# HGRN2 samples: one-hot keys by VectorE from PSUM, and the states' decay shared by ScalarE and GpSimd

## The chip, the cores and the metric

The kernel runs on the 8 NeuronCores of one Trainium2 chip; every core runs the same program on its own part of the data. The time is that of the slowest core, in device microseconds (us). TensorE multiplies matrices into PSUM; VectorE, ScalarE and GpSimd work element by element (GpSimd in SBUF only); SyncE and GpSimd start transfers between HBM and SBUF. Each engine takes its instructions strictly in program order and waits on semaphores that other engines raise.

## The reference

One inference step of a two-layer recurrent decoder, for a prompt (one sequence of 2048 tokens for each core) and for samples (16 sequences for each core, one token each). The change is in layer 1, HGRN2, for the samples alone. Cut to what matters:

```python
def layer_c(h, p, s_c, lb, norm_w, w_in, c_norm_w, w_out, ple_w, ple_g):
    u = rmsnorm(h, norm_w) @ w_in
    q, fx, v, gate = jnp.split(u, [HK_C, 2 * HK_C, 2 * HK_C + D_C], axis=-1)
    g = jnp.logaddexp(jnp.log(lb), jnp.log1p(-lb) + jax.nn.log_sigmoid(fx))
    k = (1.0 - lb) * jax.nn.sigmoid(-fx)
    o, new_c = hgrn2_scan(q * DK_C ** -0.5, k, v, g, s_c)      # 16 heads, 128 x 128 states
    ...
# for one token the scan is, for each sample b and head:
#   S[b] = exp(g[b])[:, None] * S[b] + outer(k[b], v[b])
#   o[b] = q[b] @ S[b]
```

So for each of 16 heads, the 16 samples' states of 128 x 128 float32 are decayed (each of the 128 rows by its own factor), given a rank-one update, stored, and multiplied by q.

## The kernel before

The prompt is worked through in two passes of 1024 tokens; the samples' HGRN2 heads ride along in the second pass (`ps == 1`). Layer 1 loops over the 16 heads, and `head_order` writes one order for all engines: every step has a place (head number plus the figure in `HEAD`), and each engine issues its part of the steps in the order of these places. All heads share one buffer for the samples' states, `hs_S` (128 x 16 x 128 float32), so a head's states are loaded after those of the head before are stored.

The prompt's steps of a head h: "g", "f", "q" are the projections (line 675, 16 matmuls of 512 columns each), "v0"/"v1" the values of two heads (L1146), "ln" the logarithm and the running sum on VectorE, "exp" three exponentials on ScalarE (the last two are L1624 and L1626) and two products on VectorE, q (L2124) and k (L2129); "A" the transposes of k (L1165) and the scores (L1173), "kv", "S" and "o" the states and outputs, "hn" the squares' sum and on ScalarE its logarithm and power (L1659, L1664, L1668), and "fin" the normed output on VectorE: `c_rs` times the gate (L2169) and `mixT` (L2178, L2180). "fin" of head h-1 stands just before "A" of head h, and the transposes of "A" take the PSUM pair that `mixT` reads (group O), so on TensorE L1165 waits for L2180. The gate's SiLU on ScalarE is step "g" of the next head (L1571, with a table load ahead of it).

The samples' steps of a head h in pass 1:

- "fs": sample projections; "hk": k of 16 samples is transposed (L1214) and VectorE copies it as bfloat16 to `hs_ktm` (L2119).
- "hl" on GpSimd: `hs_lm[b, b', :] = k[b] * (b == b')`, a 16 x 2048 table of one-hot keys (L2262); then the decay of the states in two halves of eight samples, u = 0 and 1 (L2267), each after its half has landed and after ScalarE has made the factors `hs_eg` (L1620).
- "hkv": for each half, TensorE makes eight outer products (L1223) into a PSUM pair, and VectorE adds them to `hs_S` (L2143). The second half's pair is the one from which ScalarE reads the gate of the next head, so on TensorE the second L1223 waits for L1571. L1165 of the same head stands behind it.
- "hc": ScalarE casts `hs_S` into `hs_lm` (L1637); "ho": q times state (L1232).
- SyncE: loads of the halves (L2348), each after the store of the same half of the head before has landed and after that head's cast; then stores (L2355), each after its addition.

GpSimd also starts the weight loads (L2229), in order with its products: weights of a pair of heads are started once TensorE has let their places go.

## Time and profile before

| | |
|---|---|
| time, median of 3 runs | 2313.03 us (2305.1 to 2314.24) |
| the profiled execution's own time | 2313.82 us |
| its span, slowest core (core 5) | 2312.5 us |
| spans of the cores 0 to 7 | 2296.5, 2282.4, 2278.5, 2295.5, 2291.9, 2312.5, 2307.6, 2297.5 us |
| busy, share of the span | PE 72%, DVE 58%, ACT 48%, POOL 18% |
| chain that ended last | PE 48%, DVE 22%, issue 13%, ACT 11%, DMA 5%, POOL 1% |

The second pass of layer 1 is the stretch from about 1655 to 2200 us on core 5. The page names engines PE (TensorE), DVE (VectorE), ACT (ScalarE), POOL (GpSimd) and SP (SyncE); a row of a timeline is one instruction or a few equal ones in a row, and what stands in brackets is how long the engine was idle before it and what it waited for. On other cores the same head comes some microseconds earlier or later.

### The profile page before, as it was taken

How to read it: one execution, taken by the hardware profiler on the slowest of the kernel's cores; microseconds unless marked ns; L12 is line 12 of the kernel's file. 1: busy time of each engine (PE TensorE's matmuls, PEld its weight loads, DVE VectorE, ACT ScalarE, POOL GpSimd, SP SyncE). 2: the span in 40 equal slices, each digit the busy share in tenths (PEclk: the TensorE clock that was granted, in tenths of full speed). 3: DMA queues.
4: the chain of work that ended last, by engine and by line, in shares of the span. 5: the costliest groups of instructions: out<-in, count | busy, mean ns of one | idle time of the engine just before them, and what ended most of it. 6: DMA issues, size and time to landing. Idle time of an engine off the chain costs nothing.

```text
span 2312.5 us, 31291 instructions; the slowest of 8 cores (2278.5 to 2312.5 us)
## 1 busy us (share of the span) xinstructions
PE 1655.7 (72%) x10650; PEld 889.5 (38%) x10650; DVE 1350.9 (58%) x1984; ACT 1105.4 (48%) x1536; POOL 418.1 (18%) x297
## 2 busy tenths in 40 slices
PE   5978576677766668767779866667777776877487
PEld 3434232333433334443434333333444443444244
DVE  4445477734777746663445458754577774577545
ACT  3766445533555425452448735543455552455313
POOL 1000000001455434420000000000233332223100
PEclk8999786888888879888899987779899897989599
DMA  9141420055565468434504141023466446543522
GB/s 174 11 63 19 73 28 1 7 67 65 81 92 92 69 79 105 91 78 119 95 33 64 28 82 19 1 46 46 57 120 114 91 86 94 99 99 75 118 51 84
DMA packets 230864, 162.90 MB, mean 70 GB/s; under 512 B 8547, under 2 KB 222863, under 8 KB 230646
## 3 DMA queue, kind: packets, MB, share of 16 engines
q0 software_dynamic: 114448, 80.26, 27.1%
q1 hardware_dynamic: 116262, 80.66, 13.6%
q8 instruction: 89, 1.46, 0.3%
q14 instruction: 65, 0.53, 0.1%
HBM read 205.65 MB, written 35.82 MB: 104 GB/s over the span
## 4 chain that ended last, share of the span: by engine, by line
PE 48%; DVE 22%; issue 13%; ACT 11%; DMA 5%; DVEq 1%; POOL 1%; ACTq 0%; SPq 0%; POOLq 0%
PE pb L675 15%; PE pb L974 6%; PE pb L845 5%; PE pb L1017 5%; PE pb L1146 3%; PE pb L922 3%; DVE c_rs L2169 2%; DVE c_U L2155 2%; DVE c_B L2102 2%; DVE c_kt L2129 2%; PE pb L789 1%; DVE mixT L2180 1%; DMA wb<-c_w_in 1%; PE pb L815 1%; PE pb L1165 1%
## 5 line engine op out<-in xcount | busy, mean ns | idle before, releaser
L675 PE MATMUL pb<-xnT,wb 128*128 128x512 bf16 x2432 | 601.8, 404 | 23.8 <-ACT xbcT L1372 6.7
L675 PEld LDWEIGHTS pb<-xnT,wb 128*128 128x128 bf16 x2432 | 246.2, 104 | 334.7 <-issue 101.7
L845 PE MATMUL pb<-mixT,wb 128*128 128x512 bf16 x512 | 131.9, 417 | 43.6 <-DVE mixT L1863 20.5
L1146 PE MATMUL pb<-wb,xnT 128*128 128x256 bf16 x1024 | 124.5, 283 | 42.2 <-DMA wb<-c_w_in 28.7
L974 PE MATMUL pb<-mixT,wb 128*128 128x512 bf16 x512 | 131.9, 421 | 17.8 <-DVE mixT L2180 10.7
L1146 PEld LDWEIGHTS pb<-wb,xnT 128*128 128x128 bf16 x1024 | 102.6, 101 | 62.2 <-issue 43.8
L1017 PE MATMUL pb<-xnT,wb 128*128 128x512 bf16 x512 | 125.2, 389 | 1.6 <-DVE hT L1887 1.6
L1165 PE MATMUL pb<-identB,c_kt 128*128 128x128 bf16 x256 | 29.6, 287 | 130.4 <-DVE mixT L2180 121.8
L1887 DVE TENSOR_TENSOR hT<-hT,pb 128x1024 f32<-128x1024 f32 x32 | 39.1, 1221 | 117.7 <-PE pb L974 117.7
L2124 DVE SCALAR_TENSOR_TENSOR c_q<-c_q,c_B 128x1024 bf16<-128x1024 bf16 x32 | 74.3, 2322 | 54.6 <-ACT c_B L1624 54.6
L1870 DVE TENSOR_TENSOR hT<-hT,pb 128x1024 f32<-128x1024 f32 x32 | 39.0, 1219 | 114.4 <-PE pb L845 114.4
L2262 POOL TENSOR_TENSOR hs_lm<-hs_ktm,hs_oh 16x2048 bf16<-16x2048 bf16 x16 | 57.6, 3597 | 229.0 <-DVE hs_ktm L2119 229.0
L1988 DVE TENSOR_TENSOR plesg<-plesg,pb 128x512 f32<-128x512 f32 x64 | 44.0, 688 | 91.2 <-ACT plesg L1533 87.8
L1632 ACT COPY c_ktm<-pb 128x1024 bf16<-128x1024 bf16 x32 | 32.4, 1012 | 135.5 <-PE pb L1165 135.5
L845 PEld LDWEIGHTS pb<-mixT,wb 128*128 128x128 bf16 x512 | 52.7, 106 | 113.9 <-issue 68.8
L2229 POOL DMA_DIRECT2D wb<-c_w_in x64 | 57.3, 902 | 212.1 <-PE pb L664 157.4
L1613 ACT CAST vtm<-pb 128x1024 bf16<-128x1024 f32 x32 | 32.4, 1012 | 131.7 <-PE pb L1146 131.7
L2229 POOL DMA_DIRECT2D wb<-ple_gate x8 | 7.1, 892 | 468.9 <-PE pb L922 282.0
L2155 DVE SCALAR_TENSOR_TENSOR c_U<-c_U,c_sce,pb 128x128 f32<-128x128 f32 x224 | 77.7, 347 | 23.7 <-DVE c_U L2155 0.5
L974 PEld LDWEIGHTS pb<-mixT,wb 128*128 128x128 bf16 x512 | 54.0, 107 | 90.6 <-issue 44.8
L1533 ACT ACTIVATE plesg<-pb 128x512 f32<-128x512 f32 x64 | 38.1, 597 | 104.3 <-PE pb L1017 104.2
L2229 POOL DMA_DIRECT2D wb<-ab_w_in x18 | 15.8, 886 | 384.2 <-PE pb L664 225.1
(334 smaller groups left out, 3671.4 us busy)
## 6 DMA issues: line engine op xcount, KB each, us to landing
wb<-c_w_in POOLq DMA_DIRECT2D x64, 512.0 KB, 14.4
wb<-ab_w_in POOLq DMA_DIRECT2D x18, 1024.0 KB, 14.8
hs_S<-sc SPq DMA_DIRECT2D x32, 512.0 KB, 5.5
cs<-hs_S SPq DMA_DIRECT2D x32, 512.0 KB, 4.7
xin<-xp SPq DMA_DIRECT2D x4, 2048.0 KB, 14.3
wb<-ab_w_out POOLq DMA_DIRECT2D x8, 1024.0 KB, 9.6
wb<-ple_gate POOLq DMA_DIRECT2D x8, 1024.0 KB, 9.8
s_S<-sbs SPq DMA_DIRECT2D x32, 256.0 KB, 3.1
```

The source lines that it names most:

```text
L675: i = T.matmul(pb[:, 512 * u:512 * u + 512], lhsT=wt[:, kc, fcol:fcol + 128], rhs=xnT[:, kc, 512 * u:512 * u + 512], start=kc == 0, stop=k ...
L845: i = T.matmul(pb[:, t0:t0 + 512], lhsT=w[:, k, (c % 4) * 128:(c % 4) * 128 + 128], rhs=mixT[:, slots[k], t0:t0 + 512], start=k == 0, stop ...
L922: i = T.matmul(pb[:, 512 * gg:512 * gg + 512], lhsT=xnT[:, kc, cs], rhs=wz[:, kc, :], start=kc == 0, stop=kc == 7)
L974: i = T.matmul(pb[:, 512 * c:512 * c + 512], lhsT=w[:, k, f0:f0 + 128], rhs=mixT[:, slot(k), 512 * u:512 * u + 512], start=k == 0, stop=k ...
L1017: i = T.matmul(pb, lhsT=weight(key)[:, kc, (c % 4) * 128:(c % 4 + 1) * 128], rhs=xnT[:, kc, 512 * u:512 * u + 512], start=kc == 0, stop=kc ...
L1146: i = T.matmul(pb[:, j * 256:(j + 1) * 256], lhsT=xnT[:, kc, t0:t0 + 128], rhs=wv[:, kc, :], start=kc == 0, stop=kc == 7)
L1165: i = T.transpose(pv[:, j * 128:(j + 1) * 128], c_kt[s][:, j * 128:(j + 1) * 128], identB[:])
L2102: V.tensor_tensor_scan(out=c_B[s][:], data0=onesF[:, 0:1].to_broadcast([128, TH]), data1=c_g[s][:, 0:TH], initial=0.0, op0=ALU.mult, op1=A ...
L2124: V.scalar_tensor_tensor(out=c_q[s][:], in0=c_q[s][:], scalar=QSCALE, in1=c_B[s][:], op0=ALU.mult, op1=ALU.mult).then_inc(*d_q.up(ps, h))
L2155: V.scalar_tensor_tensor(out=c_U[:, j, :], in0=c_U[:, j - 1, :] if j else Sc[:, h, :], scalar=c_sce[s][:, j:j + 1], in1=pb[:, j * 128:(j + ...
L2229: G.dma_start(out=weight(key), in_=src).then_inc(*w_in[PLACES[done][0]].up(key))
L2262: G.tensor_tensor(out=hs_lm[0:16], in0=hs_ktm[:].unsqueeze(1).to_broadcast([16, 16, 128]), in1=hs_oh[:].unsqueeze(2).to_broadcast([16, 16, ...
```

## The change

The one-hot keys are no longer made by GpSimd out of a bfloat16 copy, but by VectorE straight from the PSUM result of the transpose, in step "hk"; the copy and the tile `hs_ktm` go. The decay of the second eight samples' states is done by ScalarE in a new step "hd" with place 0.97, as eight instructions, one for each sample, each with a column of `hs_eg` as its scale. GpSimd keeps the decay of the first eight.

```diff
-HEAD = {..., "exp": 0.75, "hkv": 1.05, ...}
+HEAD = {..., "exp": 0.75, "hd": 0.97, "hkv": 1.05, ...}
...
# memory
-        hs_ktm = r.take("hs_ktm", [16, 128], BF16)
...
# TensorE, "hkv"
-                        pe.wait_ge(*l_hs.at("lm", h))
+                        pe.wait_ge(*d_hs.at("k", h))
...
# ScalarE
                             if h > 1:
-                                act.wait_ge(*l_hs.at("S", h - 2, 1))
+                                act.wait_ge(*l_hs.at("S", h - 2))
...
+                    elif st == "hd":
+                        act.wait_ge(*hS_in[1].at(h))
+                        act.wait_ge(*a_hs.at("eg", h))
+                        for b in range(8):
+                            A.activation(out=hs_S[:, 8 + b, :], in_=hs_S[:, 8 + b, :], func=AF.Copy, scale=hs_eg[s][:, 8 + b:9 + b]).then_inc(*a_hs.up("d", h, b))
...
# VectorE, "hk"
                         dve.wait_ge(*p_hs.at("k", h))
                         if h > 0:
-                            dve.wait_ge(*l_hs.at("lm", h - 1))
+                            dve.wait_ge(*p_hs.at("o", h - 1))
+                        dve.wait_ge(*d_hs.at("k", "oh"))
                         pb = bank.of("hk", h)
-                        V.tensor_copy(out=hs_ktm[:], in_=pb[0:16, 0:128]).then_inc(*d_hs.up("k", h))
+                        V.tensor_tensor(out=hs_lm[0:16], in0=pb[0:16, 0:128].unsqueeze(1).to_broadcast([16, 16, 128]), in1=hs_oh[:].unsqueeze(2).to_broadcast([16, 16, 128]),
+                                        op=ALU.mult).then_inc(*d_hs.up("k", h))
...
# VectorE, "hkv"
-                            dve.wait_ge(*l_hs.at("S", h, u))
+                            dve.wait_ge(*(a_hs.at("d", h, 7) if u else l_hs.at("S", h)))
...
# GpSimd, "hl"
-                    pool.wait_ge(*d_hs.at("k", "oh"))
-                    pool.wait_ge(*d_hs.at("k", h))
-                    if h > 0:
-                        pool.wait_ge(*p_hs.at("o", h - 1))
-                    G.tensor_tensor(out=hs_lm[0:16], in0=hs_ktm[:].unsqueeze(1).to_broadcast([16, 16, 128]), in1=hs_oh[:].unsqueeze(2).to_broadcast([16, 16, 128]),
-                                    op=ALU.mult).then_inc(*l_hs.up("lm", h))
                     pool.wait_ge(*a_hs.at("eg", h))
-                    for u in range(2):
-                        pool.wait_ge(*hS_in[u].at(h))
-                        G.tensor_tensor(out=hs_S[:, 8 * u:8 * u + 8, :], in0=hs_S[:, 8 * u:8 * u + 8, :],
-                                        in1=hs_eg[h % 2][:, 8 * u:8 * u + 8].unsqueeze(2).to_broadcast([128, 8, 128]), op=ALU.mult).then_inc(*l_hs.up("S", h, u))
+                    pool.wait_ge(*hS_in[0].at(h))
+                    G.tensor_tensor(out=hs_S[:, 0:8, :], in0=hs_S[:, 0:8, :], in1=hs_eg[h % 2][:, 0:8].unsqueeze(2).to_broadcast([128, 8, 128]),
+                                    op=ALU.mult).then_inc(*l_hs.up("S", h))
```

What moves on each engine (names end in numbers of buffers; the changed kernel's line numbers are up to six higher). ScalarE, head 4, behind the exponentials, before:

```order
L1659 ACTIVATE c_rs<-pb 128x1024 [waits p_hn,d_cm]
L1664 ACTIVATE c_rs<-pb 128x16 [waits p_hn]
L1668 ACTIVATE c_rs<-c_rs 128x1040 [waits a_hn]
L1571 ACTIVATE c_sgate_166<-pb 128x1024 [waits p_g]
L1632 COPY c_ktm<-pb 128x1024 [waits p_kt,p_kv]
L1637 CAST hs_lm<-hs_S 128x1024 [waits d_hs] x2
```

and in the changed kernel:

```order
L1663 ACTIVATE c_rs<-pb 128x1024 [waits p_hn,d_cm]
L1668 ACTIVATE c_rs<-pb 128x16 [waits p_hn]
L1672 ACTIVATE c_rs<-c_rs 128x1040 [waits a_hn]
L1637 ACTIVATE hs_S<-hs_S,hs_eg_176 128x128 [waits hS_in1,a_hs]
L1637 ACTIVATE hs_S<-hs_S,hs_eg_176 128x128 x7
L1570 ACTIVATE c_sgate_166<-pb 128x1024 [waits p_g]
L1631 COPY c_ktm<-pb 128x1024 [waits p_kt,p_kv]
L1641 CAST hs_lm<-hs_S 128x1024 [waits d_hs] x2
```

Between the power of head 3's norm (L1668, now L1672) and the gate of the next head (L1571, now L1570) stand eight new instructions, and the first waits for the load of the second half (`hS_in1`) and for the factors (`a_hs`).

GpSimd, heads 3 and 4 (the rows L2267 are the decay, L2262 the one-hot keys, L2229 a weight load), before:

```order
L2262 TENSOR_TENSOR hs_lm<-hs_ktm,hs_oh 16x2048 [waits d_hs,p_hs]
L2267 TENSOR_TENSOR hs_S<-hs_S,hs_eg_178 128x1024 [waits a_hs,hS_in0]
L2267 TENSOR_TENSOR hs_S<-hs_S,hs_eg_178 128x1024 [waits hS_in1]
L2262 TENSOR_TENSOR hs_lm<-hs_ktm,hs_oh 16x2048 [waits d_hs,p_hs]
L2267 TENSOR_TENSOR hs_S<-hs_S,hs_eg_177 128x1024 [waits a_hs,hS_in0]
L2267 TENSOR_TENSOR hs_S<-hs_S,hs_eg_177 128x1024 [waits hS_in1]
L2229 DMA wb<-c_w_in 128x8x256 [waits p_v]
```

and in the changed kernel (L2266 the decay, L2235 a weight load):

```order
L2266 TENSOR_TENSOR hs_S<-hs_S,hs_eg_177 128x1024 [waits a_hs,hS_in0]
L2266 TENSOR_TENSOR hs_S<-hs_S,hs_eg_176 128x1024 [waits a_hs,hS_in0]
L2235 DMA wb<-c_w_in 128x8x256 [waits p_v]
L2235 DMA wb<-c_w_in 128x8x256 [waits p_f]
L2235 DMA wb<-c_w_in 128x8x256
```

Of three products for each head one is left, and it no longer waits for VectorE.

VectorE, from the factors' differences of an even head to the score mask, before:

```order
L2113 TENSOR_TENSOR c_sc_150<-c_mid_149 128x9 [waits d_sc]
L2094 CAST hs_vs_153<-pb 16x256 [waits p_v]
L2119 CAST hs_ktm<-pb 16x128 [waits p_hs]
L2124 SCALAR_TENSOR_TENSOR c_q_147<-c_q_147,c_B_146 128x1024 [waits a_e1,a_q]
L2129 TENSOR_TENSOR c_kt_148<-c_sg_144,c_g_145 128x1024 [waits a_em,d_k]
L2169 SCALAR_TENSOR_TENSOR c_rs<-c_rs,vt,c_sgate_164 128x1040 [waits a_rs]
L2178 TENSOR_TENSOR mixT<-c_rs,hs_o_182 128x16 [waits d_f1,a_hs]
L2180 TENSOR_TENSOR mixT<-c_rs,pb 128x1024
L2143 TENSOR_TENSOR hs_S<-hs_S,pb 128x1024 [waits l_hs,p_hs] x2
```

and in the changed kernel:

```order
L2117 TENSOR_TENSOR c_sc_150<-c_mid_149 128x9 [waits d_sc]
L2098 CAST hs_vs_153<-pb 16x256 [waits p_v]
L2124 TENSOR_TENSOR hs_lm<-pb,hs_oh 16x2048 [waits p_hs]
L2130 SCALAR_TENSOR_TENSOR c_q_147<-c_q_147,c_B_146 128x1024 [waits a_e1,a_q]
L2135 TENSOR_TENSOR c_kt_148<-c_sg_144,c_g_145 128x1024 [waits a_em,d_k]
L2175 SCALAR_TENSOR_TENSOR c_rs<-c_rs,vt,c_sgate_164 128x1040 [waits a_rs]
L2184 TENSOR_TENSOR mixT<-c_rs,hs_o_181 128x16 [waits d_f1,a_hs]
L2186 TENSOR_TENSOR mixT<-c_rs,pb 128x1024
L2149 TENSOR_TENSOR hs_S<-hs_S,pb 128x1024 [waits l_hs,p_hs]
L2149 TENSOR_TENSOR hs_S<-hs_S,pb 128x1024 [waits a_hs,p_hs]
```

The product L2124 stands where the copy L2119 stood, ahead of q and k; the second addition to `hs_S` now waits for ScalarE (`a_hs`) where it waited for GpSimd (`l_hs`).

## Rows read from the trace of the kernel before

**Rows 1.** The cores: span from first to last instruction, mean granted TensorE clock.

```profile
core 5: 2312.5 us, clock 0.859
core 6: 2307.6 us, clock 0.857
```

**Rows 2.** Waits of TensorE, core 5, 1655 to 2185 us: total, times, longest.

```profile
PE pb L1165 <- DVE mixT L2180: 39.9, 12, 4.2
PE pb L1223 <- ACT c_sgate L1571: 31.1, 15, 2.2
```

**Rows 3.** Timeline of core 5, head 4: start us, duration us, instruction, [idle before].

```profile
1774.19 3.60 POOL L2262 TENSOR_TENSOR hs_lm<-hs_ktm,hs_oh 16x2048 bf16<-16x2048 bf16 x1 [17.25 <-DVE hs_ktm L2119]
...
1775.52 0.21 ACT L1620 ACTIVATE hs_eg<-c_g 128x16 f32<-128x16 f32 x1
...
1776.95 1.96 DVE L2124 SCALAR_TENSOR_TENSOR c_q<-c_q,c_B 128x1024 bf16<-128x1024 bf16 x1 [2.97 <-ACT c_B L1624]
1777.75 5.75 POOL L2267 TENSOR_TENSOR hs_S<-hs_S,hs_eg 128x1024 f32<-128x1024 f32 x2
...
1778.83 2.92 DVE L2129 TENSOR_TENSOR c_kt<-c_sg,c_g 128x1024 bf16<-128x1024 f32 x1
1779.00 1.07 ACT L1668 ACTIVATE c_rs<-c_rs 128x1040 f32<-128x1040 f32 x1
...
1780.09 1.28 ACT L1571 ACT_TABLE_LOAD   x1
...
1781.67 2.93 DVE L2169 SCALAR_TENSOR_TENSOR c_rs<-c_rs,vt,c_sgate 128x1040 f32<-128x1040 f32 x1
...
1782.55 0.60 PE L1223 MATMUL pb<-hs_vs,hs_lm 16*128 16x128 bf16 x8 [2.16 <-ACT c_sgate L1571]
...
1786.50 1.01 PE L1165 MATMUL pb<-identB,c_kt 128*128 128x128 bf16 x8 [3.35 <-DVE mixT L2180]
```

**Rows 4.** Chain of waits, core 5, head 7: start us, us, what.

```profile
1865.48 0.21 ACT hs_eg L1620
...
1877.30 1.01 PE pb L1165 x8
```

**Rows 5.** Timeline of core 5, head 0: the scaling of q on VectorE.

```profile
1661.82 6.26 DVE L2124 SCALAR_TENSOR_TENSOR c_q<-c_q,c_B 128x1024 bf16<-128x1024 bf16 x1 [0.43 <-ACT c_B L1624]
```

**Rows 6.** Timeline of core 6, head 11, whose states land late.

```profile
2028.21 0.21 ACT L1620 ACTIVATE hs_eg<-c_g 128x16 f32<-128x16 f32 x1
...
2032.03 1.21 DVE L2129 TENSOR_TENSOR c_kt<-c_sg,c_g 128x1024 bf16<-128x1024 f32 x1
...
2035.43 1.90 POOL L2267 TENSOR_TENSOR hs_S<-hs_S,hs_eg 128x1024 f32<-128x1024 f32 x1 [4.41 <-DMA hs_S<-sc]
...
2036.18 0.61 PE L1165 MATMUL pb<-identB,c_kt 128*128 128x128 bf16 x8 [0.35 <-DVE mixT L2180]
```

**Rows 7.** Timeline of ScalarE, core 5: short instructions in a row.

```profile
121.00 0.27 ACT L1411 ACTIVATE rr<-pb,vt 128x16 f32<-128x16 f32 x1
121.16 0.28 ACT L1412 ACTIVATE gi<-pb,vt 128x16 f32<-128x16 f32 x1
...
336.64 0.27 ACT L1465 COPY btm<-pb 128x128 bf16<-128x128 bf16 x1
336.80 0.63 ACT L1484 CAST Sb<-Sssm 128x512 bf16<-128x512 f32 x1
```

**Rows 8.** Groups of VectorE, core 5, by form: busy us, mean ns of one.

```profile
L1926 DVE TENSOR_TENSOR cbm<-pb,mle 128x128 f32<-128x128 f32 x32 | 9.2, 287 | 12.7 <-PE pb L905 12.7
...
L2143 DVE TENSOR_TENSOR hs_S<-hs_S,pb 128x1024 f32<-128x1024 f32 x32 | 37.9, 1216 | 8.9 <-PE pb L1223 6.9 <-POOL hs_S L2267 2.0
```

**Rows 9.** Timeline of core 5, heads 1 and 3: when second halves land.

```profile
1692.19 1.07 ACT L1668 ACTIVATE c_rs<-c_rs 128x1040 f32<-128x1040 f32 x1
...
1699.30 1.89 POOL L2267 TENSOR_TENSOR hs_S<-hs_S,hs_eg 128x1024 f32<-128x1024 f32 x1 [2.21 <-DMA hs_S<-sc]
...
1755.04 1.90 POOL L2267 TENSOR_TENSOR hs_S<-hs_S,hs_eg 128x1024 f32<-128x1024 f32 x1 [2.89 <-DMA hs_S<-sc]
```

More of the change, by code:

```diff
@@ L175, in weight_source @@
     return D["c_w_in"], 0, 8, col + 256 * i, 256
-HEAD = {"g": 0.0, "f": 0.22, "ln": 0.40, "q": 0.42, "fs": 0.34, "hk": 0.60, "hl": 0.62, "exp": 0.75, "hkv": 1.05, "A": 1.16, "hc": 1.20,
+HEAD = {"g": 0.0, "f": 0.22, "ln": 0.40, "q": 0.42, "fs": 0.34, "hk": 0.60, "hl": 0.62, "exp": 0.75, "hd": 0.97, "hkv": 1.05, "A": 1.16, "hc": 1.20,
         "kv": 1.36, "S": 1.38, "ho": 1.50, "o": 1.74, "hn": 1.95, "fin": 2.05}
 def head_order(ps):
-    out = [(h + at, st, h) for h in range(16) for st, at in HEAD.items() if ps == 1 or st not in ("fs", "hk", "hl", "hkv", "hc", "ho")]
+    out = [(h + at, st, h) for h in range(16) for st, at in HEAD.items() if ps == 1 or st not in ("fs", "hk", "hl", "hd", "hkv", "hc", "ho")]
     if ps == 0:
```

## The prediction

> **What bounds the kernel now.** I read the spans of the cores first [rows 1]: core 5 sets the time, core 6 is 4.9 us behind it, so a gain has to reach both. The change touches only the 16 heads of the second pass. There the waits of TensorE come next [rows 2]: its largest is for `mixT`, 39.9 us in 12 waits ahead of the transposes L1165, and the second largest is for the gate `c_sgate`, 31.1 us in 15 waits ahead of the second group of outer products L1223. Both stand once in nearly every head, at the same place. The timeline of one head [rows 3] shows the race. I call eg the start of `hs_eg` (1775.52 in head 4). From there two chains run to the transposes:
>
> - ScalarE: exponentials, norm (L1668 ends at 1780.07, eg + 4.55), table load, gate, L1223 of the second half at 1782.55 (eg + 7.0). With its 0.60 us it would let L1165 go at eg + 7.65.
> - VectorE: q, k, `c_rs`, `mixT`, and L1165 at 1786.50, eg + 10.98. This one ends last.
>
> VectorE's chain is long because of GpSimd. q takes 1.96 us, k 2.92 and `c_rs` 2.93, though k takes 1.21 where GpSimd has nothing to do [rows 6]. The edges match as if the two excluded each other: GpSimd's one-hot product ends at 1777.79 and q about 1.1 later; the two decays take 5.75 us from 1777.75 to 1783.50, where one alone takes 1.9 [rows 6, 9], and `c_rs` ends 1.1 after them [rows 3]. In head 0 q even takes 6.26 us [rows 5]. The Trainium skill ("SBUF — State Buffer", Who interferes with whom) says that a VectorE instruction with two SBUF inputs and a GpSimd instruction that reads SBUF exclude each other for their whole length, and that one with a single SBUF input does not take part; the trace agrees.
>
> Over the heads of core 5 the distance from eg to L1165 is 10.8 to 11.0 in heads 2, 4, 6 and 14, and 11.1 to 11.8 in heads 5, 7, 11, 12 and 13 (head 7: 11.82 [rows 4]); heads 8 to 10 carry the output projection between. The best case is in the trace already: in head 11 of core 6 the states land late, GpSimd stands still, and L1165 starts at eg + 7.97 [rows 6]. Heads 1 and 3 of core 5 are also of that sort, with 9.8 and 9.7.
>
> **The change part by part.**
>
> One-hot keys to VectorE. Removed are GpSimd's 3.60 us [rows 3] and the copy; added is a product of 2048 columns from PSUM, with one SBUF input. VectorE's products from PSUM take 287 ns for 128 columns and 1216 for 1024 [rows 8], 1.04 ns a column, so 2.28 us for 2048. It starts where the copy did, at the latest 0.3 ahead of 1774.19, and ends by about 1776.3; VectorE was idle for 2.97 us ahead of q at 1776.95 [rows 3]. Cost 0. Where the cover is thinner it costs up to 0.3 us a head; the next projection waits for the same PSUM pair, and has about 2 us to spare before the gate is read. I take 0 and keep 0 to 0.3.
>
> Half of the decay away from GpSimd. It now starts its one decay at about eg + 0.3 and ends it at eg + 2.2. q, at eg + 1.43, still waits for that and ends at eg + 3.3, as before; k then takes 1.21 and ends at 4.6; `c_rs` needs the norm (eg + 4.55) and takes 1.3; `mixT` takes 0.2 and 1.2 and ends at about eg + 7.5. VectorE's chain shrinks by over 3 us and L1165 could go at about 7.7.
>
> The other half on ScalarE, ahead of the gate. A 128-column copy is followed by the next instruction after 0.16 us, and so is a 16-column one with a pointer operand [rows 7]. The second lacks 112 columns, at about 0.83 ns (1.02 us for the gate's 1024 less a fixed 0.18) 0.09 us: 0.25 from one to the next, 8 of them 7 x 0.25 + 0.38 = 2.1; I add 0.2 for reading SBUF rather than PSUM: 2.3 us. Bounds: 0.16 apart, 1.5 us; no overlap at 0.38 each, 3.1. All of it is on ScalarE's chain: L1165 at 4.55 + 0.05 + 2.3 + 2.46 (table load to L1223) + 0.6 = eg + 9.95. ScalarE takes over as the one that ends last. The Trainium skill ("ScalarE: Activation LUTs", What ACT_TABLE_LOAD costs) gives 186 ns plus 0.833 a column, 93 more for a pointer operand and an overlap of 93; as an estimate that is 2.4 us for the eight, and by it the sum below would be 1.4 us smaller.
>
> So each head changes by 9.95 less what it had. Core 5: heads 2, 4, 6 -0.9 each, -2.7; heads 5, 7, 11, 12, 13 -1.6 on average, -8.1; heads 1 and 3 +0.4 together; heads 8, 9, 10 -1.75 each, -5.2, because k's lost 1.7 (2.92 to 1.21) stands ahead of the output block's eviction; head 14 -1.7 through the store, load and prompt-embedding load behind its additions. Head 0: q no longer takes 6.26, and ScalarE's chain ends it 2.6 earlier. Sum -19.9 us. Core 6 has the short head 11 and another like it (head 1, 8.3), which get longer, and sums to -17.
>
> A wait that is new. ScalarE now waits for the second half's load where GpSimd did, in order, with gate, evictions and all later exponentials behind it. In head 1 that half lands at 1699.3, and L1668 has ended at 1693.26: 6.0 us of stall. In head 3 it lands at 1755.04, 4.0 us after the norm; in head 5 about 1.2 [rows 9]. These are the heads in which weight loads run beside the states' loads; in the others the half is there 2 to 13 us ahead. Against that, the first half is added about 3 us earlier and the second 0.6 to 2, so stores and loads start earlier, and the weight load that stood behind the decays starts some 5 us earlier and is out of the way. I take 5 us of the 11 and keep 0 to 11.
>
> TensorE's clock. L1165 takes 1.01 us after 3.35 us of idling [rows 3] and 0.61 after 0.35 [rows 6], half speed against most of full speed. In the changed kernel the two gaps of 2.16 and 3.35 become one of about 4.4, so I expect the low level to stay at this place, and count nothing.
>
> Core 5: -20 + 5 = -15; core 6: -17 + 7 = -10, which makes 2298 in both. The profiled execution took 2313.8 against a median of 2313.0, so the median is forecast at **2298**, -0.65%.
>
> **The rivals.**
>
> A. No change that can be measured (that is within 0.5%, 11.6 us, about what a measurement of this kernel can tell). The eight instructions take 3.1 us: 0.8 x 14 = 11 less gain; or all 11 us of stalls stay: -20 + 11 = -9. Either alone gives 2304 to 2309. For it: the landings in rows 9 are measured. Against it: the stalls are in two or three heads only.
>
> B. More gain. The eight overlap to 0.16, 1.5 us, 0.8 x 14 = 11 more, and the stalls are nearly gone: 2285. For it: the copy in rows 7. Against it: the pointer operand cost 0.15 in a 16-column instruction.
>
> C. Slower. ScalarE's stall on the load feeds itself: a late head leaves its cast late, and the next load waits for that cast, while the weight loads keep their pace. If odd heads 1 to 15 stall by 5 us each, that is 40 less 20: 2333. It decides from 31 us of stall in all, where the gain of 20 and 11 more are used up. Against it: even heads now have over 9 us to spare.
>
> D. The change doesn't do what it says: q and k stay long because the remaining decay meets them. Then VectorE's chain ends with k still at 2.9, at eg + 9.4, still hidden under ScalarE's 9.95. So this alone costs nothing and isn't counted.
>
> **How the numbers follow.** Forecast (-12 to -20 us) 0.42; A 0.33; B 0.12; C 0.13. Faster by over 0.5%: 0.42 + 0.12 = 0.54, of which I give 0.02 to the middle since 2298 is near the edge: 0.52. Within: 0.36. Slower: 0.12, since C's small cases end in the middle. Range 2284 to 2316: B's end, and A with both of its causes (-20 + 11 + 11 = +2); C lies outside.
>
> **What would show it.** In the profile after: k at 1.2 us in most heads and q at about 2; the product to `hs_lm` on VectorE at 2.3 and no wait of q behind it; eight activations of `hs_S` spanning 2.3 us; TensorE's waits for `mixT` ahead of L1165 nearly gone, those for the gate about 4.4 us a head; L1165 at eg + 10. ScalarE waiting for the load of `hs_S` in heads 1 and 3, 5 us in all. Wrong would be: VectorE's product over 3 us, activations over 3 us, or waits for that load in many heads.

## The result, and the profile after

The changed kernel takes 2276.86 us (median of 4 runs, 2272.02 to 2279.5) against 2313.64 of the kernel before, measured beside it: ratio 0.9851, interval 0.9817 to 0.9884, that is -34 us. A repetition gave 0.9882, -27 us (below). The forecast was 2298, -0.65%. The change is faster, by about twice what was forecast, and the time lies below the range that the prediction gave (2284 to 2316). All ratios, and the differences in us worked out from them, leave out the slow executions, in which the cores of a die are granted a lower clock (here 2423.72 us, one of four of the kernel before).

| | before | after |
|---|---|---|
| span, slowest core | 2312.5 (core 5) | 2278.5 (core 0) |
| core 5, core 6 | 2312.5, 2307.6 | 2263.0, 2250.8 |
| head 0's eg to head 15's eg, core 5 | 492.8 | 472.6 |
| the same, mean of 8 cores | 493.6 | 471.8 |
| head 15, eg to the transposes, by core | 14.0 to 27.9 | 13.5 to 13.7 |
| from there to the end | 131.4 to 132.8 | 130.7 to 130.9 |
| GpSimd busy, slowest core | 418.1 | 314.0 |

"eg" is, as in the prediction, the start of `hs_eg` of a head. What lies ahead of head 0's eg is the same code in both; it ends anywhere from 1630 to 1660 us, by core and execution, and no difference there is read as an effect.

The cores of the changed kernel: span and granted clock (rows that answer to [rows 1]):

```profile
core 0: 2278.5 us, clock 0.865
...
core 5: 2263.0 us, clock 0.870
core 6: 2250.8 us, clock 0.871
```

The waits of TensorE on core 5, 1655 to 2185 us: total, times, longest (against [rows 2]):

```profile
PE pb L1222 <- ACT c_sgate L1570: 57.6, 14, 7.0
...
PE pb L1164 <- DVE mixT L2186: 3.5, 1, 3.5
```

The wait for `mixT`, 39.9 us in 12 before, has all but gone, and the wait for the gate has grown from 31.1 to 57.6.

The timeline of core 5, head 4 (against [rows 3]): start us, duration us, instruction, [idle before]:

```profile
1759.38 2.28 DVE L2124 TENSOR_TENSOR hs_lm<-pb,hs_oh 16x2048 bf16<-16x2048 f32 x1 [0.25 <-PE pb L1213]
1761.20 0.21 ACT L1619 ACTIVATE hs_eg<-c_g 128x16 f32<-128x16 f32 x1
...
1761.62 1.90 POOL L2266 TENSOR_TENSOR hs_S<-hs_S,hs_eg 128x1024 f32<-128x1024 f32 x1 [27.52 <-ACT hs_eg L1619]
...
1762.63 1.96 DVE L2130 SCALAR_TENSOR_TENSOR c_q<-c_q,c_B 128x1024 bf16<-128x1024 bf16 x1 [0.97 <-ACT c_B L1623]
1764.51 1.21 DVE L2135 TENSOR_TENSOR c_kt<-c_sg,c_g 128x1024 bf16<-128x1024 f32 x1
...
1765.66 2.43 ACT L1637 ACTIVATE hs_S<-hs_S,hs_eg 128x128 f32<-128x128 f32 x8
1765.85 1.30 DVE L2175 SCALAR_TENSOR_TENSOR c_rs<-c_rs,vt,c_sgate 128x1040 f32<-128x1040 f32 x1
...
1767.42 1.21 DVE L2186 TENSOR_TENSOR mixT<-c_rs,pb 128x1024 bf16<-128x1024 f32 x1
1768.11 1.28 ACT L1570 ACT_TABLE_LOAD   x1
1769.40 1.02 ACT L1570 ACTIVATE c_sgate<-pb 128x1024 bf16<-128x1024 f32 x1
...
1770.57 1.01 PE L1222 MATMUL pb<-hs_vs,hs_lm 16*128 16x128 bf16 x8 [4.50 <-ACT c_sgate L1570]
...
1771.51 1.03 PE L1164 MATMUL pb<-identB,c_kt 128*128 128x128 bf16 x8
```

VectorE is through with `mixT` at 1768.63, while ScalarE has just begun its table load. k takes 1.21 us where it took 2.92, `c_rs` 1.30 where it took 2.93; q still takes 1.96. ScalarE's chain ends last, and the transposes of k (L1165, now L1164) start 10.3 us after eg instead of 11.0. In what follows "the transposes" are these. Over the heads on core 5 this distance is 8.2 in head 0, 10.0 to 10.3 in heads 1 to 7 and 12 to 14, and 15.8, 17.6, 14.3 in heads 8 to 10 (before 17.0, 23.3, 15.9).

**What the forecast lacks: the end of head 15.** There TensorE also transposes the prompt embeddings (L1001, now L1000), which SyncE loads, and it does so ahead of head 15's transposes of k. Before, on core 5, the waits of TensorE, 1655 to 2185 us, have as their third row

```profile
PE pb L1001 <- DMA pin_c<-pp: 17.5, 1, 17.5
```

and the timeline shows the issues of the two queues (SPq is SyncE's, POOL's weight loads L2229 are GpSimd's):

```profile
2144.90 0.94 POOL L2229 DMA_DIRECT2D wb<-c_w_out  x1 [10.60 <-PE pb L664]
2146.19 0.38 SPq L2348 DMA_DIRECT2D hs_S<-sc  x1
2146.72 0.48 SPq L2309 DMA_DIRECT2D pin_c<-pp  x1
```

The view of the tile `pin_c` gives the time from the issue to the landing, here of the kernel before:

```profile
DMA to landing us min/median/max: 22.7/22.7/22.7
```

In the changed kernel, core 5, the issues are (the row of SyncE's two state loads ends with the second, 0.53 us ahead of `pin_c`)

```profile
2105.87 3.02 SPq L2347 DMA_DIRECT2D hs_S<-sc  x2
2109.03 0.48 SPq L2308 DMA_DIRECT2D pin_c<-pp  x1
2110.30 0.94 POOL L2235 DMA_DIRECT2D wb<-c_w_out  x1 [15.65 <-PE pb L663]
```

and the landing of `pin_c`

```profile
DMA to landing us min/median/max: 10.0/10.0/10.0
```

The order has turned round. Before, the second state load and the embedding load went out behind the weight load of `c_w_out`, and the embeddings took 22.7 us; after, both go out ahead of it, and they take 10.0. The transposes of head 15 come 13.5 us after eg instead of 26.5: 13.1 us less on core 5 and 14.4 on core 6, the two slowest before. Core 2 and core 4 gain 0.7 and 0.5 there: they had 14.2 and 14.0 already.

A second thing was foreseen in the wrong place: ScalarE's stall on the states' load. There is none in heads 1, 3 and 5. It stands in head 11; on core 5 the waits of ScalarE have

```profile
ACT hs_S L1637 <- DMA hs_S<-sc: 2.8, 1, 2.8
```

and core 0, timeline of its head 11:

```profile
2024.24 2.44 ACT L1637 ACTIVATE hs_S<-hs_S,hs_eg 128x128 f32<-128x128 f32 x8 [5.55 <-DMA hs_S<-sc]
...
2029.16 1.00 PE L1222 MATMUL pb<-hs_vs,hs_lm 16*128 16x128 bf16 x8 [9.70 <-ACT c_sgate L1570]
```

TensorE waits out the stall in full behind the gate. Cores 1, 2, 4 and 6 have none. In head 1 of core 5 the order has turned round too: before, two weight loads went out at 1678.06 and the state loads behind them at 1679.45; after, the state loads go out at 1657.43 and the weights at 1662.52.

### The profile page after: what moved, and what is told of

It is laid out like the page before. It is cut to its first block, busy times and chain, and to the rows that moved or that the text cites. A ratio compares the mean times of both kernels' runs of the same rounds, so it can differ in the third digit from the quotient of the medians.

```text
span 2278.5 us, 31175 instructions; the slowest of 8 cores (2243.3 to 2278.5 us)
## 1 busy us (share of the span) xinstructions
PE 1633.6 (72%) x10469; PEld 891.2 (39%) x10650; DVE 1328.8 (58%) x1984; ACT 1142.2 (50%) x1664; POOL 314.0 (14%) x265
## 3 DMA queue, kind: packets, MB, share of 16 engines
q1 hardware_dynamic: 116262, 80.66, 13.5%
## 4 chain that ended last, share of the span: by engine, by line
PE 47%; DVE 20%; ACT 14%; issue 13%; DMA 4%; DVEq 1%; POOL 1%; ACTq 0%; another core or an unknown queue 0%; SPq 0%; POOLq 0%
PE pb L674 14%; PE pb L973 6%; PE pb L844 5%; PE pb L1016 4%; PE pb L921 3%; PE pb L1145 3%; DVE c_U L2161 2%; DVE c_B L2106 2%; ACT hs_S L1637 2%; PE pb L788 1%; PE pb L1164 1%; ACT sq L1283 1%; DMA wb<-c_w_in 1%; PE pb L814 1%; DVE c_rs L2175 1%
## 5 line engine op out<-in xcount | busy, mean ns | idle before, releaser
L674 PE MATMUL pb<-xnT,wb 128*128 128x512 bf16 x2361 | 588.7, 403 | 32.9 <-ACT xbcT L1371 6.9
L844 PE MATMUL pb<-mixT,wb 128*128 128x512 bf16 x496 | 129.8, 419 | 40.6 <-DVE mixT L1867 20.9
L973 PE MATMUL pb<-mixT,wb 128*128 128x512 bf16 x500 | 128.5, 416 | 18.9 <-DVE mixT L2186 10.8
L1016 PE MATMUL pb<-xnT,wb 128*128 128x512 bf16 x498 | 122.9, 388 | 2.5 <-DVE hT L1891 1.6
L1164 PE MATMUL pb<-identB,c_kt 128*128 128x128 bf16 x256 | 29.8, 288 | 87.5 <-DVE mixT L2186 81.4
L2235 POOL DMA_DIRECT2D wb<-c_w_in x64 | 57.3, 901 | 230.8 <-PE pb L663 172.2
L1579 ACT ACTIVATE c_sg<-pb 128x1024 f32<-128x1024 f32 x32 | 32.7, 1023 | 106.8 <-PE pb L674 106.8
L1504 ACT CAST xnT<-hT 128x1024 bf16<-128x1024 f32 x32 | 33.4, 1043 | 99.3 <-DVE hT L1891 99.3
L2106 DVE TENSOR_TENSOR_SCAN c_B<-onesF,c_g 128x1024 f32<-128x1024 f32 x32 | 82.2, 2568 | 0.0
L921 PE MATMUL pb<-wb,xnT 128*128 128x512 bf16 x252 | 77.1, 470 | 0.4 <-issue 0.2
## 6 DMA issues: line engine op xcount, KB each, us to landing
xin<-xp SPq DMA_DIRECT2D x4, 2048.0 KB, 14.2
wb<-ab_w_out POOLq DMA_DIRECT2D x8, 1024.0 KB, 10.3
```

The source lines that it names most:

```text
L674: i = T.matmul(pb[:, 512 * u:512 * u + 512], lhsT=wt[:, kc, fcol:fcol + 128], rhs=xnT[:, kc, 512 * u:512 * u + 512], start=kc == 0, stop=k ...
L844: i = T.matmul(pb[:, t0:t0 + 512], lhsT=w[:, k, (c % 4) * 128:(c % 4) * 128 + 128], rhs=mixT[:, slots[k], t0:t0 + 512], start=k == 0, stop ...
L921: i = T.matmul(pb[:, 512 * gg:512 * gg + 512], lhsT=xnT[:, kc, cs], rhs=wz[:, kc, :], start=kc == 0, stop=kc == 7)
L973: i = T.matmul(pb[:, 512 * c:512 * c + 512], lhsT=w[:, k, f0:f0 + 128], rhs=mixT[:, slot(k), 512 * u:512 * u + 512], start=k == 0, stop=k ...
L1016: i = T.matmul(pb, lhsT=weight(key)[:, kc, (c % 4) * 128:(c % 4 + 1) * 128], rhs=xnT[:, kc, 512 * u:512 * u + 512], start=kc == 0, stop=kc ...
L1164: i = T.transpose(pv[:, j * 128:(j + 1) * 128], c_kt[s][:, j * 128:(j + 1) * 128], identB[:])
```

## The experiments

First the changed kernel once more, beside later runs:

> The changed kernel once more, to stand beside the three that follow on one chip. Ratio to the kernel before 0.982 to 0.988.

Measured: 2273.0 us (median of 5), ratio 0.9882 [0.9842, 0.9922], -27 us. The interval overlaps that of the first, 0.9851, and the difference says how far two comparisons differ.

All times are ratios to the kernel before on the same chip; the stretches and landings in the text are from one profiled execution each.

**Only the embedding load, in the kernel before.** It is issued ahead of head 14's stores instead of behind head 15's state loads.

```diff
-                        if h == 15:
+                        if h == 14:
                             sp.wait_ge(*d_kt.at(ps, 14))
                             sp.wait_ge(*p_hs.at("k", 14))
                             load_p(ps, 1)
```

> The kernel before with one edit: the load of the prompt's embedding (1 MB) for layer 1 is started by SyncE ahead of head 14's stores, not behind head 15's state loads. Nothing else is changed. Theory P (part of the changed kernel's gain is that this load gets ahead of three weight loads and lands in time): TensorE's wait for it (17.5 us on core 5 before) goes, the stretch from head 15's factors to its transposes falls from 14 to 28 us to about 13.5 on every core, the stretch of heads 0 to 15 stays at 490 to 496 us, and the time falls by 8 to 14 us, to 2300 to 2305, ratio about 0.995. Rival Q (the wait went because there was less to wait for, all engines being earlier by the same amount, and the order of the transfers does not matter): the wait stays above 10 us on the slow cores and the ratio is 0.998 to 1.002.

Measured: 0.9971 [0.9949, 0.9992]. The load takes 5.4 to 6.9 us; head 15's transposes come 13.8 to 14.0 us after eg on the eight cores; the heads take 489 to 496 us as before. So the wait alone is worth 7 us (2 to 12 by the interval), less than the 13 of core 5, since cores that waited less come next: before, this wait was 17.5 and 18.8 us on cores 5 and 6, 8.1 to 14.0 on cores 0, 1, 3 and 7, and 5.2 and 2.7 on cores 2 and 4. The interval lies below 1, but reaches into rival Q's ratios (0.998 to 1.002); it is the landings and the 14 us that tell theory P from Q.

**The same in the changed kernel.**

> The changed kernel with the prompt-embedding load ahead of head 14's stores. Theory P: in the changed kernel this load is already ahead of the weight loads, so nothing is left to gain: head 15's stretch 12 to 13.5 us as against 13.5, ratio the same within 0.002. Rival: a wait for it is still in the changed kernel, the gain is over 5 us.

Measured: 0.9896 [0.9851, 0.9942], head 15 at 13.5. Nothing was left to gain there: the change had already taken what the first experiment takes.

**One part of the change alone.** The keys on VectorE, with GpSimd decaying both halves:

> One part of the change alone: the one-hot keys by VectorE from PSUM; GpSimd decays both halves of the states, ScalarE none. Theory T (GpSimd and VectorE's two-input products exclude each other; the last of two chains sets the start of the transposes): GpSimd's first decay ends at eg + 2.2 and q at eg + 3.3 as in the changed kernel, the second decay runs ahead of k, so k takes 2.9 us and VectorE's chain ends at eg + 9.4, ScalarE's at 7.65. The transposes start at eg + 9.4 against 10.2 in the changed kernel, the heads' stretch is 8 to 12 us shorter than the changed kernel's 470, and the time is 2265 to 2275, ratio 0.980 to 0.985. Rival (taking GpSimd off needs both parts): the transposes start at eg + 10.8 or later as before, the ratio is above 0.990.

Measured: 0.9911 [0.9886, 0.9937]. Transposes at eg + 9.2 (heads 0 to 8 in 226.7 to 230.3 us), but heads 8 to 11 took 132 us as before, and the embedding load went out 0 to 1.4 us behind the weights, took 13.8 to 22.3 us, and head 15 came at 15.8 to 24.6. So the transposes came as theory T has it, but the time did not: the ratio lies in the rival's range (above 0.990), and these two stretches are what T left out.

The decay shared with ScalarE, with the keys on GpSimd:

> The other part alone: ScalarE decays half of the states ahead of the gate, GpSimd makes the one-hot keys and decays the other half. Theory T: GpSimd's keys end at eg + 2.3 and q at 3.4, the decay stands ahead of k (2.9 us), VectorE's chain ends at eg + 9.4 and is hidden by ScalarE's 10.2, so regular heads are as long as in the changed kernel; head 0 keeps its long q. Time within 3 us of the changed kernel, 2274 to 2282, ratio 0.984 to 0.987. Rival (the keys' move is what brought the gain): ratio 0.992 or more.

Measured: 0.9897 [0.9849, 0.9946]. Transposes at eg + 10.0 to 10.3 in heads without a stall, as with both parts, although k still takes 2.91: ScalarE's chain hides it. Head 15 at 12.3, with the load ahead of the weights on all cores. Stalls in heads 1, 3, 5 or 11 on some cores (12 to 16 us from eg). The ratio is above the 0.984 to 0.987 expected and below the rival's 0.992; the interval holds some of both. Each part alone has most of the whole gain (-20 and -24 us, against -27 and -34 for both), and the two do not add.

**ScalarE's eight instructions behind the gate.** Place 1.02 instead of 0.97, one figure in `HEAD`:

```diff
-HEAD = {..., "hd": 0.97, ...}
+HEAD = {..., "hd": 1.02, ...}
```

> The changed kernel with the eight decays of ScalarE one place later, behind the gate of the next head (place 1.02 for 0.97). Same instructions. Theory T (ScalarE's chain ends last in the changed kernel, by the 2.4 us of the eight): gate and second outer products start 2.4 us earlier, VectorE's chain becomes the last, the transposes start at eg + 8.0 in place of 10.2, 2.2 us in 13 to 15 heads, so 28 to 33 us less: 2244 to 2250, ratio 0.970 to 0.973. Rival (something else sets the heads' length once VectorE is free, the wait for the gate being only where it shows): the eight behind the gate delay the second addition and the casts, and the gain over the changed kernel is under 8 us, ratio above 0.981.

Measured: 0.9793 [0.974, 0.9845]. Transposes at eg + 7.7 in even heads and 8.2 in odd ones, heads 0 to 8 in 214 to 217 us: ScalarE's eight instructions ahead of the gate cost the changed kernel 2.6 us in even heads and 1.8 to 2.1 in odd ones. But here the embedding load took 16 to 24 us on every core (head 15 at 18.7 to 27.4), which gave about 10 us of it back, and the ratio lies between the two that were expected (0.970 to 0.973, and above 0.981).

**Both: the decay behind the gate, and the early embedding load.**

> The changed kernel with both moves: ScalarE's eight decays behind the gate, and the prompt-embedding load ahead of head 14's stores. Theory P: of the 28 us that the gate's move took from the heads, 7 to 14 came back as the wait for this load (head 15: 21 to 27 us from the factors to the transposes); with the load early that falls to 12 or 13, and the time is 10 to 13 us below the gate's move alone: 2242 to 2248, ratio 0.972 to 0.975. Rival Q: the wait stays, as the other transfers are what is slow, ratio 0.978 or more.

Measured: 0.9746 [0.9713, 0.9779], -58 us. Head 15 at 13.0 to 13.8 again. This version beats both kernels; its interval lies clear of the changed kernel's.

**The late gate with the keys on GpSimd**, to see whether the first part of the change is worth anything then.

> GpSimd still makes the one-hot keys, ScalarE decays half of the states, behind the gate (order number 1.02 instead of 0.97): that is the run with decay and late gate together, without the move of the keys. Theory K (once the gate is no longer last, the GpSimd keys beside VectorE's q and k show): the transposes come 8.6 to 9.6 us after eg, against 7.7 to 8.2 with the keys on VectorE; the stretch of heads 0 to 8 takes 219 to 228 us. Rival N (the move of the keys is worth nothing in either order): 7.7 to 8.2, stretch 214 to 217. The wait for the prompt-embedding load is told apart: the transposes of head 15 come at 13 to 27 us, depending on how close behind the load of c_w_out it starts. Ratio to before .972 to .982.

Measured: 0.9872 [0.9828, 0.9915]. Transposes at 9.2 (even) and 9.7 to 10.0 (odd), heads 0 to 8 in 230.8 us on all cores against 217.0 with the keys on VectorE. Mechanism K holds, its size was set too low (a stretch of 219 to 228 us and a ratio of 0.972 to 0.982 were expected). The keys' move is worth nothing in a plain head while ScalarE's gate is last, and 1.7 us a head when it is not.

**All sixteen samples on ScalarE**, GpSimd with no tensor work in a head.

```diff
-                        act.wait_ge(*hS_in[1].at(h))
                         act.wait_ge(*a_hs.at("eg", h))
-                        for b in range(8):
-                            A.activation(out=hs_S[:, 8 + b, :], ...)
+                        for b in range(16):
+                            act.wait_ge(*hS_in[b // 8].at(h))
+                            A.activation(out=hs_S[:, b, :], ...)
...
```

> The changed kernel with the decay of all 16 samples on ScalarE, ahead of the gate, sample by sample; GpSimd decays nothing, so no tensor work of GpSimd is left in a head. Theory S (the gate behind the activations sets the transposes: 0.30 us for each activation in front of it): 16 activations take 4.8 to 4.9 us instead of 2.43, the transposes come 12.5 to 12.7 us after eg in heads that had 10.0 to 10.3, the eight heads up to head 8 take 248 to 252 us instead of 231; sum 30 to 38 us above the changed kernel, ratio to before 1.000 to 1.003. Rival G (GpSimd's half is the last thing that slows VectorE's q, and its absence gives back as much): transposes 10.3 to 11.3 after eg, ratio .987 to .994.

Measured: 1.0023 [1.0001, 1.0045]. Transposes at 12.6 in every plain head, heads 0 to 8 in 251.7 us. Each activation ahead of the gate costs 0.29 us (2.3 for eight). q and k take 1.20 to 1.23 us in this kernel, in every head.

**Why does the same load of 1 MB take 7 us in one kernel and 24 in another?** First the changed kernel with the load held until the q projection of head 15:

```diff
+                            sp.wait_ge(*p_q.at(ps, 15))
                             load_p(ps, 1)
```

> The changed kernel with the prompt-embedding load held back until TensorE has done head 15's q projection, which is also what lets go two of the weight loads (some 5 us later than it is started in the changed kernel). Theory P: 5 us of delay cost much more than 5, since three weight loads are then ahead on the same engines: landing 18 to 23 us after its start, not 10, TensorE waits 13 to 18 us, time 2288 to 2292, ratio 0.990 to 0.993. Rival Q (the landing does not depend on the order): the delay costs at most its 5 us, less the slack: 2276 to 2281, ratio 0.985 to 0.987.

Measured: 0.9887 [0.9854, 0.992]; it took 12.1 to 13.3 us and head 15 came at 17.8 to 18.9. The landings of 18 to 23 that theory P expected of a start behind the weights did not come; the ratio lies between P's and Q's. Then with the start just behind the weight load (a wait for `d_kv.at(ps, 14, 1)` in its place):

> The changed kernel, with one wait more ahead of the prompt-embedding load: it is held until the second of head 14's running sums is there, so that it starts about 19.4 us after head 14's eg, some 1.5 us BEHIND the load of c_w_out (17.9). Theory B (the price of this load is set by whether it starts in the two microseconds behind the weight load, on rings and engines that still carry it): it takes 20 to 24 us as in the kernel before and not the 7 to 13 of the changed kernel, lands 40 to 43 us after head 14's eg, and head 15's transposes come 23 to 26 us after eg on every core instead of 13.5; time 10 to 12 us above the changed kernel's, ratio to before .991 to .993. Rival Q (the load simply takes 10 to 13 us, whenever it starts here): it lands 30 to 33 after eg, the transposes come 13.5 to 16 after eg, ratio .986 to .989.

Measured: 0.9868 [0.9829, 0.9907]; it started 1.0 us behind the weights, took 13.3 to 14.8, head 15 at 16.3 to 17.8. Theory B missed its 20 to 24; rival Q, at 10 to 13, is nearer, and is missed too, though the ratio is in its range (0.986 to 0.989). And the kernel before with the load held until the q projection:

> The kernel before, with its prompt-embedding load held back until head 15's q projection is done: it starts about 22.5 us after head 14's eg instead of 18.7 to 20.4, so some 4 us behind the load of c_w_out instead of 0.1 to 1.8. Theory B (only a start in the two microseconds behind the weight load is dear): it takes 12 to 14 us instead of up to 24, lands at 34 to 37 instead of up to 44, and although it starts LATER the transposes of head 15 come 18 to 20 us after eg on all cores instead of 14 to 28; the slowest cores gain up to 8 us, the quickest lose 4; time 0 to 7 us below before, ratio .997 to 1.000. Rival Q (a late start costs its delay): 2 to 4 us are added on every core, transposes at 17 to 31, ratio 1.001 to 1.002.

Measured: 0.9995 [0.9968, 1.0022]; it started 3.9 us behind the weights and took 13.6 to 19.9, head 15 at 19.2 to 25.7. The time falls into B's range, but only two of the eight landings fall into its 12 to 14: the start of this load by itself does not decide.

What orders all these runs is one thing more: where head 15's *second state load* stands, which is ahead of the embedding load on the same queue. Over the 80 pairs of core and kernel (ten kernels, without the three that issue the embedding load early; offsets in us against the issue of the `c_w_out` load, worked out from the timelines):

| second state load | embedding load | pairs | took, us |
|---|---|---|---|
| ahead, by 0.6 to 3.4 | ahead, by 0.07 to 2.8 | 29 | 6.5 to 12.3, one 15.5 |
| ahead, by 1.5 to 2.6 | behind, by 1.0 to 3.9 | 16 | 12.1 to 14.8 |
| within 0.51 of it, either way | behind, by 0.0 to 3.9 | 24 | 9.6 to 20.0 |
| behind, by over 0.5 | behind, by over 1.0 | 11 | 19.4 to 24.2 |

The kernel before alone shows the same: its core 4 (state load 0.38 ahead) had the embeddings in 9.6 us, core 1 (0.03 ahead) in 14.5, core 0 (0.37 behind) in 19.3, cores 5 and 6 (1.29 and 0.75 behind) in 22.7 and 24.2.

That was found after the fact, so it was tested from the other side: nothing changes on SyncE, but GpSimd's load of `c_w_out` is held back until the q projection of head 15.

```diff
                     for j in PLACES[done][1]:
                         pool.wait_ge(*marks.at("w_free", WEIGHTS[j]))
+                    if done == len(WEIGHTS) - 4:
+                        pool.wait_ge(*p_q.at(1, 15))
```

In the kernel before:

> The kernel before, with GpSimd's load of the last block of c_w_out held until head 15's q projection is done (it starts about 22.9 us after head 14's eg instead of 18.6), so that head 15's second state load (18.2 to 19.9) and the prompt-embedding load (18.7 to 20.4) are both issued AHEAD of it; nothing on the SP queue is changed. Theory O (the order decides: in the runs so far the prompt-embedding load took 6.5 to 12.3 us on the cores on which both stand ahead of the weight load, 12 to 15 with only the state load ahead, and 19 to 24 with the state load over 0.5 us behind): it takes 7 to 12.5 us on all eight cores, lands by 33, and head 15's transposes come 14 to 16.5 us after eg instead of 14 to 28; ratio .995 to .998. Rival L (the long landings come from when the load starts, or from the other cores' traffic, not from this order): as before, 10 to 24 us, transposes 14 to 28, ratio .999 to 1.001.

Measured: 0.9958 [0.994, 0.9977]; 6.8 to 11.1 us on all eight cores, head 15 at 13.9 (one core 14.8). Core 5, the issues of the two queues:

```profile
2122.19 3.16 SPq L2350 DMA_DIRECT2D hs_S<-sc  x2
2125.50 0.48 SPq L2311 DMA_DIRECT2D pin_c<-pp  x1
2129.64 0.94 POOL L2231 DMA_DIRECT2D wb<-c_w_out  x1 [14.95 <-PE pb L675]
```

and the landing of `pin_c`:

```profile
DMA to landing us min/median/max: 6.8/6.8/6.8
```

This is the order of the changed kernel, with the code of the kernel before. And in the kernel with the longest landings, the changed one with the late gate:

> The same hold of the weight load (to about 19.3 us after head 14's eg instead of 15.0), in the changed kernel with the decays behind the gate (order number 1.02), where the prompt-embedding load took 16 to 24 us on every core. Theory O: it takes 7 to 12.5 us, lands by 29, and the transposes of head 15 come 13 to 14 us after eg instead of 18.7 to 27.4, as with the load moved ahead of the stores; ratio .973 to .977. Rival L: 16 to 24 us, transposes 19 to 27, ratio .978 to .981.

Measured: 0.9741 [0.9704, 0.9779], as good as the early load's 0.9746; 6.8 to 10.6 us instead of 15.8 to 24.2, head 15 at 13.1 to 13.9. Theory O held on 16 of 16 cores (five of them, at 6.8 to 6.9 us, just under its 7), and rival L (start time, or the other cores' traffic) fell: the embedding load starts when it did, and lands early.

## Why the prediction was wrong

The direction was right, the size not. The steps, one by one:

- **The step that failed is "head 14 -1.7 through the store, load and prompt-embedding load".** It moved the load forward with its duration kept. Measured on core 5: where this term has 1.7, the transposes of head 15 come 13.1 us earlier after eg, since the load starts 3.7 us earlier after head 14's eg (16.7 against 20.4) and takes 12.6 us less. The 17.5 us of TensorE's wait were in the trace, third in the very view from which the first two rows of [rows 2] are taken, on the core that sets the time, and I never asked what ended them. The first experiment and the hold of the weight load each give this term by itself, for the time of the slowest core: 7 and 10 us (0.9971 and 0.9958).
- **Stalls, +5 (of 0 to 11): wrong place, and in sum too large for most cores.** They were read off the landings of [rows 9] with the issue times kept. Measured: none in heads 1, 3 and 5; one in head 11, 2.8 us on core 5, 5.55 on core 0, none on cores 1, 2, 4 and 6. The sentence that stores, loads and the weight load all come forward was in the prediction; it decided more than the 6 us of credit that it got.
- **Heads: sum near, but for the stalls.** Without head 14's term, -18.2 was forecast for core 5 between the egs of heads 0 and 15, -13 with the 5 us of stalls, and -20.1 measured (-21.8 in the mean of the cores). Heads 0 to 7 gave -5.9 where -8.1 was forecast, since the transposes come at 10.3 and not 9.95: the second L1222 now takes 1.01 us and not 0.60 [rows 3], being at the low level of the clock, 1.2 GHz, after 4.5 us of idling (the clock rows are below). Heads 8 to 10 gave more, -8.5 against -5.2 from eg to the transposes, most of it in head 9 (23.3 to 17.6), and the stretch from head 8 to head 11 on core 5 even 11.6; the keys alone left that stretch at 132, ScalarE's half alone brought it to 124 on six of the eight cores. Why was not looked into further, and that the two errors nearly cancel is luck.
- **The durations held.** Product of keys 2.28 forecast, 2.28 measured; eight activations 2.3 against 2.43; k 1.21; `c_rs` 1.30. By the estimate from the Trainium skill ("ScalarE: Activation LUTs", What ACT_TABLE_LOAD costs) the eight were 2.4; the trace agrees with it more closely than with my 2.3.
- **Which engine is last: right.** ScalarE's gate takes over from VectorE. It could have been avoided by placing the eight instructions behind the gate: that is worth another 31 us (0.9746 against 0.9882, both without the embedding wait), over half of the best version's 58.
- **GpSimd against VectorE: right.** k, `c_rs` and head 0's q (6.26 to 1.20) went to their undisturbed times. But `c_rs` had been at 2.93 in only six of core 5's sixteen heads, and at 1.29 or 1.30 in the others, so head 4 in [rows 3] is not typical in that. With no GpSimd work at all q falls from 1.96 to 1.22 as well, so the 0.74 us left in q are the one decay that remains. That agrees with the rule of the Trainium skill named in the prediction ("SBUF — State Buffer", Who interferes with whom).
- **The clock, 0: nearly.** The low level at the transposes stayed, and spread to the outer products ahead of them. Core 5, head 4, stretches around the first group, the second group and the transposes (us, busy and instructions of each engine, granted clock, DMA share, GB/s):

```profile
1765.40:1766.10 0.70, 0.67 (x9) 0.45 (x8) 0.57 (x2) 0.70 (x3) 0.00 (x0) 1.00 1.19 83
1770.60:1771.50 0.90, 0.90 (x8) 0.71 (x8) 0.00 (x0) 0.00 (x0) 0.00 (x0) 0.50 0.77 234
1771.60:1772.50 0.90, 0.90 (x10) 0.90 (x11) 0.82 (x1) 0.00 (x0) 0.00 (x0) 0.50 0.97 289
```

The sum now closes within the intervals: -21.8 us from the heads, -7 to -10 from the end of head 15 (the two runs that do only this; -7.2 in the mean of the cores, 20.7 to 13.5), and -1.4 from there to the end, together -30 to -33; the two comparisons measured -34 and -27, and their intervals overlap. The forecast had nothing for the last stretch, and what shortens it was not looked into.

The rivals: B named a larger gain, but by activations that overlap more (they did not: 2.43) and by stalls that are nearly gone (they are, on four of the eight cores). A, no change, is outside both intervals. C, a stall that feeds itself, happened nowhere, and neither did D: k went to 1.21.

Why does the order of issue count for so much? The Trainium skill ("DMA: Bandwidth & Descriptors", Queues, rings and completion order) says that the transfers of one queue are worked off in order on each DMA engine, and that an engine takes turns between queues, one packet at a time. The trace agrees with the first half: in the kernel before, core 5, the second state load took 14.7 us behind the weights, where it took 6.0 in the changed kernel, and the embeddings landed 8.5 us after it. It also agrees with the second half once both queues are at work. Packets, MB and share of the 16 engines by queue (q0 is GpSimd's, q1 SyncE's), kernel before, core 5, 2152 to 2158 us:

```profile
q0 software_dynamic: 728, 0.73, 81.6%
q1 hardware_dynamic: 727, 0.37, 31.3%
```

The packets are even, and the bytes are not: a packet of the state load holds half of what one of the weights holds. SyncE's queue starts 121 packets a microsecond here. In the changed kernel, from 2110 to 2114 us, no packet of the weights has started yet, and SyncE's queue starts 402 a microsecond:

```profile
q1 hardware_dynamic: 1606, 0.96, 84.1%
```

So a load that runs beside the weights goes at less than a third of that pace, packet by packet, and the state load, though only half as large, has as many packets to get through as the embedding load (an estimate: 512 KB at the 0.37 MB of these 727 packets, and 1024 KB at the 0.37 MB of the 360 that the same queue starts from 2161 to 2164 us, with the embeddings, make some 1000 packets either way). Behind the weights the two together pay this price twice.

What stays open is the start. Just behind the weights' issue, from 2147 to 2151 us, SyncE's queue started almost nothing in the kernel before, although the state load had been issued at 2146.19:

```profile
q0 software_dynamic: 395, 0.40, 89.4%
q1 hardware_dynamic: 62, 0.03, 4.1%
```

In the changed kernel it was the weights, issued at 2110.30, that had not begun by 2114. What holds the later queue back for these 3 to 4 us no row here shows, and no run was made for it.

## What to carry to other kernels

When a change moves one engine forward, list the transfers near every long wait of the slowest core, on both queues, in order of issue, and ask for which pair the order could turn round; a load that is waited for belongs ahead of the large loads of the other queue, and a wait that costs 17.5 and 18.8 us on two cores and 5.2 and 2.7 on two others points to such a pair. And put new work for an engine behind what the others wait for: the same eight instructions made a head 1.8 to 2.6 us longer ahead of the gate than behind it. Two parts of a change that shorten one chain do not add until the rival chain is out of the way; try them in both orders before judging one useless.

## What the runs showed of the hardware

- A load of 1 MB issued by SyncE took 5.2 to 7.4 us with little beside it (the three kernels that issue it early), 6.5 to 12 ahead of a 1 MB weight load of GpSimd's queue (15.5 once), 12 to 15 behind it, and 19 to 24 where a 0.5 MB load of its own queue stood behind the weights too. A difference of 1 us in the moment of issue turned one into another: with GpSimd's keys and the late gate, the cores that issued it 0.44 to 0.74 us ahead of the weights had it in 6.5 to 7.6 us, those within 0.1 ahead to 0.34 behind in 14.9 to 15.8.
- Where both queues had work, each started as many packets as the other (728 and 727 in 6 us), though those of one held half as many bytes.
- Eight ScalarE instructions of 128 columns on one SBUF tile, with a column of factors each, take 2.43 us, 0.29 apart; sixteen take 4.76, with the same step.
- Eight outer products of 128 columns take 1.01 us after 4.5 us of idling and 0.60 after 2.2 [rows 3].
